# The second weight chunk split on GpSimd, and one k tile moved behind the transposes, at four half norms

**Profile.** The page is one execution under the profiler, slowest core; times in us unless marked ns, Lnnn a source line. Parts: engine busy times, 40 slices in busy tenths (PEclk is TensorE's granted clock), DMA queues, the critical chain, the costliest instruction groups (busy, mean ns, idle before and its releaser), DMA issues.

```text
span 2267.7 us, 31019 instructions
## 1 busy us (share of the span) xinstructions
PE 2206.8 (97%) x11712; PEld 1829.7 (81%) x11712; DVE 1276.8 (56%) x2125; ACT 905.5 (40%) x1491; POOL 266.7 (12%) x442
## 2 busy tenths in 40 slices
PE   8999999998999999999999999999989999999998
PEld 6888887876788888888878888888878888888886
DVE  6754764556653363365356766456466756555554
ACT  4222224447642222225247543233254755432432
POOL 2200220035400020010036000000000430000000
PEclk9999999999999999999999999999999999999999
DMA  8854973331034284273321233332322112323322
GB/s 268 287 187 145 318 272 98 94 103 38 11 112 111 80 277 125 75 266 111 105 75 58 79 93 89 106 93 83 96 65 68 64 38 76 101 84 102 104 86 88
DMA packets 259508, 268.26 MB, mean 118 GB/s; under 512 B 9110, under 2 KB 202173, under 8 KB 259405
## 3 DMA queue, kind: packets, MB, share of 16 engines
q1 hardware_dynamic: 237677, 188.25, 28.0%
q0 software_dynamic: 21728, 78.63, 9.9%
HBM read 263.62 MB, written 12.66 MB: 122 GB/s over the span
## 4 chain that ended last, share of the span: by engine, by line
PE 84%; DVE 5%; ACT 5%; DMA 3%; issue 2%; POOL 2%; SPq 0%; DVEq 0%; POOLq 0%; ACTq 0%
PE bank L344 15%; PE bank L345 14%; PE bank L346 14%; PE bank L350 11%; PE bank L351 11%; PE bank L352 11%; PE bank L1824 2%; PE bank L1799 2%; PE bank L1775 2%; DVE w_lo L327 1%; DMA raw<-in_ffn_w_in_dram 1%; POOL probs L1982 1%; ACT probs L1860 1%; ACT w_hi L323 1%; ACT xT_hi L770 1%
## 5 line engine op out<-in xcount | busy, mean ns | idle before, releaser
L344 PE MATMUL bank<-xT_hi,w_hi 128*128 128x512 f32 (+1 forms) x1624 | 620.3, 382 | 7.6 <-DVE xT_lo L786 3.8
L346 PE MATMUL bank<-xT_hi,w_lo 128*128 128x512 f32 (+1 forms) x1624 | 618.3, 381 | 0.0
L345 PE MATMUL bank<-xT_lo,w_hi 128*128 128x512 f32 (+1 forms) x1624 | 618.3, 381 | 0.0
L327 DVE TENSOR_TENSOR w_lo<-raw,w_hi 128x2048 fp32r<-128x2048 f32 (+3 forms) x202 | 415.4, 2057 | 332.3 <-ACT w_hi L323 330.5
L323 ACT ACTIVATE w_hi<-raw 128x2048 fp32r<-128x2048 f32 (+3 forms) x202 | 347.8, 1722 | 457.1 <-PE bank L352 400.2
L344 PEld LDWEIGHTS bank<-xT_hi,w_hi 128*128 128x128 f32 x1624 | 304.6, 188 | 70.9 <-DVE xT_lo L786 4.9
L346 PEld LDWEIGHTS bank<-xT_hi,w_lo 128*128 128x128 f32 x1624 | 304.6, 188 | 59.2
L345 PEld LDWEIGHTS bank<-xT_lo,w_hi 128*128 128x128 f32 x1624 | 304.6, 188 | 58.3
L350 PE MATMUL bank<-w_hi,hid_hi 128*128 128x512 f32 x704 | 278.1, 395 | 0.0
L351 PE MATMUL bank<-w_lo,hid_hi 128*128 128x512 f32 x704 | 277.8, 395 | 0.0
L352 PE MATMUL bank<-w_hi,hid_lo 128*128 128x512 f32 x704 | 277.7, 395 | 0.0
(11 more groups left out here) (318 smaller groups left out, 2783.2 us busy)
## 6 DMA issues: line engine op xcount, KB each, us to landing
raw<-in_ffn_w_in_dram SPq DMA_DIRECT2D x40, 1024.0 KB, 6.1
raw<-in_f_win_dram SPq DMA_DIRECT2D x40, 1024.0 KB, 6.0
mod_w<-in_mod_w_dram POOLq DMA_DIRECT2D x48, 512.0 KB, 5.5
mod_w_more<-in_mod_w_dram POOLq DMA_DIRECT2D x48, 512.0 KB, 5.9
raw<-in_ffn_w_out_dram SPq DMA_DIRECT2D x24, 768.0 KB, 4.5
raw<-in_f_wout_dram SPq DMA_DIRECT2D x24, 768.0 KB, 4.4
raw<-in_a_wqkv_dram SPq DMA_DIRECT2D x12, 1024.0 KB, 5.1
skewed_strips<-bias_strips POOLq DMA_DIRECT2D x32, 320.0 KB, 6.7
```

What stands on the lines that cost most here:

```text
L327: dve.tensor_tensor(out=w_lo[:, slot, :n], in0=raw[:, slot, :n], in1=w_hi[:, slot, :n].bitcast(f32), op=ALU.subtract).then_inc(lo_done, 1)
L344: pe.matmul(o, lhsT=w[0], rhs=xs[0], start=first, stop=False)
L345: pe.matmul(o, lhsT=w[0], rhs=xs[1], start=False, stop=False)
L346: return pe.matmul(o, lhsT=w[1], rhs=xs[0], start=False, stop=last)
```

**Starting point.**

| what | value |
|---|---|
| time, median of 3 runs | 2266.49 us (2265.28 to 2269.62) |
| profiled execution, its own time | 2269.2 us |
| its span | 2267.7 us |
| PE busy (TensorE matmul) | 2206.8 us, 97% of the span |
| DVE busy (VectorE) | 1276.8 us, 56% |
| ACT busy (ScalarE) | 905.5 us, 40% |
| POOL busy (GpSimd) | 266.7 us, 12% |
| chain that ended last | PE 84%, DVE 5%, ACT 5%, DMA 3%, issue 2%, POOL 2% |
| granted TensorE clock, mean | 0.991 of full speed |

**Reference program.**

```python
def rms_norm(x, g):
    y = x32 * lax.rsqrt(jnp.mean(x32 * x32, axis=-1, keepdims=True) + EPS) * g
...
def swiglu(h, w_in, w_out):
    gate, up = jnp.split(h @ w_in, 2, axis=-1)
    return (jax.nn.silu(gate) * up) @ w_out
...
    x = x + mix @ w_mix_out                                          # out_1
    x = x + 0.5 * swiglu(rms_norm(x, ffn2_norm), ffn2_w_in, ffn2_w_out)   # ffn2
...
    # second block, each layer: modulated norm, attention, output product with a gate,
    # modulated norm, feed-forward with a convolution over tokens (ffn3, ffn4)
    qkv = (hn @ wqkv).reshape(B, S, 3, A_HEADS, A_HEAD_DIM)           # qkv
```

**Change tried.** At the four entries GpSimd makes both `w_hi` and `w_lo` of the second chunk, as soon as the chunk has landed and its slot is free; ScalarE and VectorE no longer do so there, and wait for GpSimd's counts before they go on to the third chunk. And at the same entries TensorE issues the second half's sixteen transposes ahead of the first half's eighth k tile instead of behind it.

```diff
+        def split_pool(pool, c, slot, land, n=CHUNK):
+
+            pool.wait_ge(raw_landed[slot], land)
+            pool.wait_ge(used, c - 2)
+            pool.wait_ge(hi_done, c - 2)
+            pool.tensor_copy(w_hi[:, slot, :n], raw[:, slot, :n]).then_inc(hi_done, 1)
+            pool.wait_ge(hi_done, c - 1)
+            pool.wait_ge(lo_done, c)
+            pool.tensor_tensor(out=w_lo[:, slot, :n], in0=raw[:, slot, :n], in1=w_hi[:, slot, :n].bitcast(f32),
+                               op=ALU.subtract).then_inc(lo_done, 1)
...
                 self.stats_act(act, 3)
-                second(act)
+                if second is not None:
+                    second(act)
                 self.half_act(act, 1, range(KT))
...
                     for part in range(2):
-                        if part:
-                            self.norm.half_pe(pe, 1)
                         for kt in range(KT):
+                            if part == 0 and kt == KT - 1:
+                                self.norm.half_pe(pe, 1)
                             self.norm.part(pe, kt, part)
...
-            def second_split(self, act):
-                split_hi(act, self.pair_c(0, 0, 0) + 1, self.slot(1), self.land(1, 0))
+            def second_split(self, pool):
+                split_pool(pool, self.pair_c(0, 0, 0) + 1, self.slot(1), self.land(1, 0))
...
                         one(h, 0, 0, None, self.norm.parts == 1)
+                        if self.norm.parts == 2:
+                            act.wait_ge(hi_done, self.pair_c(0, 0, 1) - 1)
                         one(h, 0, 1)
...
-                    split_lo(dve, c + 1, self.slot(u + 1))
+                    if split:
+                        split_lo(dve, c + 1, self.slot(u + 1))
...
+                        one(h, 0, 0, first, self.norm.parts == 1)
+                        if self.norm.parts == 2:
+                            dve.wait_ge(lo_done, self.pair_c(0, 0, 1) + 1)
                         one(h, 0, 1)
...
             att_1.done(pool)
+            ffn2.second_split(pool)
             modulation_pool(pool, N_EARLY, N_PANELS, HEADS_A + HEADS_B)
+            qkv.second_split(pool)
             tables_pool(pool, range(HEADS_A + HEADS_B, HEADS_A + HEADS_B + 4))
...
             rope_pool(pool)
+            ffn3.second_split(pool)
             att_latent.pool(pool)
+            ffn4.second_split(pool)
```

More of the change, by code:

```diff
@@ L1096, in pair, with one @@
                                       op=ALU.subtract).then_inc(pair_free[u], 1)
-                def one(h, i, u, between=None):
+                def one(h, i, u, between=None, split=True):
                     c = self.pair_c(h, i, u)
-                    split_lo(dve, c + 1, self.slot(u + 1))
+                    if split:
+                        split_lo(dve, c + 1, self.slot(u + 1))
                     k = PAIRS2 * h + i
@@ L1108, in one, with half @@
                             mod_columns(dve, k)
-                def half(h, first=None, later=None):
-                    if first:
-                        one(h, 0, 0, first)
+                def half(h, first=None, later=None, apart=False):
+                    if apart:
+                        one(h, 0, 0, first, self.norm.parts == 1)
+                        if self.norm.parts == 2:
+                            dve.wait_ge(lo_done, self.pair_c(0, 0, 1) + 1)
                         one(h, 0, 1)
-                    with dve.Fori(1 if first else 0, PAIRS2 - 1) as i:
+                    with dve.Fori(1 if apart else 0, PAIRS2 - 1) as i:
                         for u in range(2):
@@ L1187, in half @@
                         add(TOK - 1)
[L1189 to L1194, removed]
+                half(0, first, later, True)
+                half(1)
         class TokenGemm:
@@ L1312, in pe_halves @@
                 for part in range(2):
-                    if part:
-                        norm.half_pe(pe, 1)
                     for kt in range(KT):
+                        if part == 0 and kt == KT - 1:
+                            norm.half_pe(pe, 1)
                         norm.part(pe, kt, part)
@@ L2396, in pe, with second_split @@
                     self.v.pe(pe, p)
-            def second_split(self, act):
-                next_hi(act, self.qk.units[0][0])
+            def second_split(self, pool):
+                c = self.qk.units[0][0] + 1
+                split_pool(pool, c, c % 2, landed(c))
             def act(self, act):
@@ L2403, in act @@
                     if u and self.qk.starts(u):
+                        if u == 2:
+                            act.wait_ge(hi_done, c - 1)
                         next_hi(act, c)
@@ L2410, in dve @@
                 for u, (c, *_) in enumerate(self.qk.units):
-                    if self.qk.starts(u):
+                    if u and self.qk.starts(u):
+                        if u == 2:
+                            dve.wait_ge(lo_done, c + 1)
                         next_lo(dve, c)
@@ L2939, in _ @@
             att_1.act(act, cmp_act)
-            out_1.act(act, norm_ffn2, ffn2.second_split)
-            ffn2.act(act, qkv.second_split, (modulated.sem, 1))
+            out_1.act(act, norm_ffn2, None)
+            ffn2.act(act, None, (modulated.sem, 1))
             qkv.act(act)
             att_chunked.act(act, {1: row_g1.act})
-            out_2.act(act, norm_ffn3, ffn3.second_split, row_g2.act, rope_act, (modulated.sem, 2))
+            out_2.act(act, norm_ffn3, None, row_g2.act, rope_act, (modulated.sem, 2))
             ffn3.act(act, latent.second_split, (modulated.sem, 3))
@@ L2948, in _ @@
             att_latent.act(act, {1: row_g3.act})
-            out_3.act(act, norm_ffn4, ffn4.second_split, row_g4.act, None, (modulated.sem, 5))
+            out_3.act(act, norm_ffn4, None, row_g4.act, None, (modulated.sem, 5))
             ffn4.act(act)
```

**Forecast.** It took TensorE to bound all four entries, with only its idle time there to win: 0.9 us each at qkv, ffn3 and ffn4 plus 0.6 us at ffn2, 3.3 us in all, giving 2263.2 us, range 2259.8 to 2267.0.

**Outcome.** The edit cost 0.68% of the run time.

| | before | after |
|---|---|---|
| time, median | 2267.45 us (6 runs, 2265.28 to 2269.62) | 2283.24 us (6 runs, 2282.24 to 2284.18) |
| ratio, 95% interval | | 1.0068 [1.0059, 1.0078] |
| profiled execution: its own time, span | 2269.2 us, 2267.7 us | 2282.44 us, 2280.9 us |

The kernel became 15.8 us slower by the medians, 0.70%; the interval of the ratio lies wholly above 1. Lines have moved in the kernel after: old L344, L611, L741, L783 and L786 are now L355, L622, L752, L794 and L797; GpSimd's copy and subtraction are L335 and L338.

The account below looks back on a forecast made before the run.

Parts of the forecast that it names:

- GpSimd's price: Second chunk at the entries: GpSimd's subtraction about 6 us plus copy the same, 12 us, within 15 us until TensorE asks.
- the sum: Gain over the four entries: 0.9 us each at qkv, ffn3 and ffn4, 0.6 us at ffn2, 3.3 us in all.
- The way to a slower time that it named: GpSimd at half rate beside busy VectorE, 24 us; TensorE waits 9 us per entry, about 2302 us; chance of slower 0.13.
- The waits for the second chunk's w_lo: TensorE's waits of 0.6 to 0.7 us at each of qkv, ffn3 and ffn4, none on ffn2; qkv's 0.6 goes away.
- The moved transposes: Second half's transposes ahead of the eighth k tile: at qkv part 1 starts about 0.3 us earlier, not 0.9.
- that relief: At the entries, ScalarE's copy of 1.9 us leaves the evacuation's path; no gain of its own was stated.

**Why the prediction was wrong.**

It forecast 2263.2 us, a gain of 3.3 us; the kernel took 2283.24 us against 2267.45, and the range ended at 2267.0.

**Main cause.** While GpSimd's subtraction of a 128x2048 chunk runs (4.5 to 4.8 us), VectorE's instructions on the path of the norm that take all their data from SBUF do not finish. Two subtractions to xT_lo that took 0.76 us took 4.05, and a scaling of 128x1024 took 3.49 us instead of 0.75. TensorE then idled up to 2.4 us at ffn2 and 4.1 to 4.4 us at qkv, ffn3 and ffn4. With those GpSimd instructions merely added to the kernel before, useless and off every dependency of the norm, the kernel took 2286.44 us against 2268.64; with only GpSimd's subtraction taken back from the changed kernel it took 2268.44.

**The step that failed** is GpSimd's price. The prediction counted it as GpSimd's own time against a deadline: 12 us within 15, so free. The own time was even shorter, 6.6 us (the 12 us were scaled up from an addition on 64 partitions of 248 columns, which the prediction took for a subtraction), and w_lo was ready at 1039.15 at qkv, 13.6 us before TensorE's first use of it at 1052.78. The price was paid by VectorE, which the sum treated as untouched: its instructions took 15.3 us longer in all. The way to a slower time that it named, GpSimd at half its rate and TensorE waiting for w_lo, did not happen: none of the four entries waited for GpSimd's w_lo.

**What is held up** fits inputs, not load. Beside GpSimd's subtraction a VectorE instruction with two SBUF inputs (xT_lo from act_g and xT_hi) ran on until GpSimd's end, and so did a one-input scaling from SBUF to SBUF that alone runs 1024 columns in 0.75 us. One with a PSUM input ran at its usual pace (0.94 us for two, 0.53 us for one). A bandwidth shared by all of VectorE's work would be expected to slow each of these by some share; that is argued, since no run changed only where an input lies. The Trainium skill's page SBUF — State Buffer, section "Who interferes with whom", states this as an exclusive lock: "A DVE instruction with two SBUF inputs contends with a GpSimd instruction that reads SBUF", and likewise one in a 2-port mode, which it says `tensor_scalar`, the operation of the scaling, can enter; the one that comes second blocks fully. The trace agrees: VectorE's blocked subtractions begin 0.8 to 1.1 us after GpSimd's, and the first of them ends only 0.3 us after it. Which mode the scaling ran in, no run here shows.

**The second price, TensorE's clock,** was not in the sum at all. After idling 4.1 to 4.4 us at three entries TensorE ran 4.0 us each at the granted clock 0.50 (1.2 GHz), and some 3 us more at a mean of 0.70 to 0.75, a stretch behind which it was back at 1.00. Of the 16.4 us that the four entries lost, 9.7 are waits of TensorE; the other 6.7 I put down to this clock. That share is by subtraction and was not tried apart. An estimate from the rows of qkv comes near it: 18 matmuls that follow one another every 0.12 us at full clock took 4.0 us, and sixteen transposes took 2.51 us against 1.97 at ffn2 at full clock, so about 2.4 us at this entry and 7 us at three.

**What was right.** The waits for the second chunk's w_lo went away, 2.0 us in all against 1.9 forecast. The moved transposes took 1.6 us off TensorE's waits for xT_lo when done alone, of the order forecast (0.3 to 0.6 us at each entry), but that kernel's ratio of 0.9992 [0.9979, 1.0005] to the kernel before cannot be told from no change. With GpSimd making the copy alone, ScalarE's 1.9 us left the path and the time still stayed (2268.44 us): that relief, to which the sum gave no number of its own, was worth nothing measurable.

**What to carry to other kernels.**

Before moving work to an idle GpSimd, list what VectorE does in that stretch. Here an instruction with two inputs in SBUF, or a scaling from SBUF to SBUF, that began behind a GpSimd instruction lasted until GpSimd's had ended. So price the move by GpSimd's longest instruction on VectorE's path, not by GpSimd's own deadline alone. In a trace such a hold does not show as idle time: VectorE is busy, and its busy sum rises while its work falls (here from 1276.8 to 1282.9 us with four subtractions fewer), so compare the durations of one form. Where the held engine feeds TensorE, add what a lower clock costs behind the idle time, as it did here after idles of 4.1 to 4.4 us.

**What the runs showed that I had not expected.**

GpSimd copied 128x2048 float32 to float32r in 1.89 us, as fast as ScalarE's 1.90; a two-input subtraction of the same size took 4.69 us against VectorE's 2.29. And an idle of TensorE of 2.4 us at ffn2 left its clock at 1.00, while the one of 4.1 us at qkv was followed by 0.50.
